# Eight of the twelve modulation products of a transformer kernel: split weights as the moving operand, or raw fp32 weights as the stationary one

**Profiler page.** One profiled execution on the slowest core, in us unless ns is written; L12 is line 12 of the kernel. 1 busy time (PEld: TensorE's weight loads), 2 busy tenths in 40 slices (PEclk: granted clock), 3 DMA queues, 4 the chain that ended last, 5 costly groups with the idle time before them and its releaser, 6 DMA issues. The chain is left out here.

```text
span 2070.5 us, 28323 instructions
## 1 busy us (share of the span) xinstructions
PE 1894.7 (92%) x10026; PEld 1607.4 (78%) x10026; DVE 1219.4 (59%) x1679; ACT 1066.8 (52%) x1520; POOL 71.5 (3%) x67
## 2 busy tenths in 40 slices
PE   5969998889999978989998989998989998998998
PEld 4858987778888848878877978876868886887886
DVE  6576655559989934455554755545555554445554
ACT  5434445457777725654444454445544444655443
POOL 0000000000000000010001010001010001001000
PEclk9879999979999989999998999999999998999999
DMA  9535553339989924345553545544346553334552
GB/s 354 108 103 176 184 158 121 129 109 374 370 314 373 374 77 154 112 147 188 185 180 125 189 162 186 182 152 152 106 139 203 186 189 124 121 115 158 185 182 72
DMA packets 104176, 373.55 MB, mean 180 GB/s; under 512 B 12952, under 2 KB 13408, under 8 KB 104082
## 3 DMA queue, kind: packets, MB, share of 16 engines
q1 hardware_dynamic: 100866, 362.29, 51.1%
q0 software_dynamic: 3216, 9.97, 2.2%
HBM read 369.06 MB, written 3.15 MB: 180 GB/s over the span
## 5 line engine op out<-in xcount | busy, mean ns | idle before, releaser
L655 DVE TENSOR_TENSOR s_wlo<-s_raw,s_whi 128x1024 fp32r<-128x1024 f32 x670 | 805.5, 1223 | 557.9 <-ACT s_whi L648 555.1
L648 ACT CAST s_whi<-s_raw 128x1024 fp32r<-128x1024 f32 x684 | 705.8, 1051 | 632.4 <-PE work L1201 417.7
L1201 PE MATMUL work<-s_whi,s_xth 128*128 128x512 f32 x928 | 373.0, 402 | 31.3 <-DVE s_wlo L655 14.5
L1201 PE MATMUL work<-s_wlo,s_xth 128*128 128x512 f32 x928 | 364.6, 393 | 0.0
L1201 PE MATMUL work<-s_whi,s_xtl 128*128 128x512 f32 x928 | 364.2, 392 | 0.0
L1201 PE MATMUL acc<-s_whi,s_oth 128*128 128x512 f32 x768 | 302.9, 394 | 20.2 <-DVE s_otl L1874 20.2
L1201 PE MATMUL acc<-s_wlo,s_oth 128*128 128x512 f32 x768 | 301.3, 392 | 0.0
L1201 PE MATMUL acc<-s_whi,s_otl 128*128 128x512 f32 x768 | 301.2, 392 | 0.0
L1201 PE MATMUL work<-s_xth,s_whi 128*128 128x256 f32 x800 | 237.6, 297 | 4.6 <-issue 2.3
L1201 PEld LDWEIGHTS work<-s_whi,s_xth 128*128 128x128 f32 x928 | 175.6, 189 | 77.8 <-issue 22.8
L1201 PE MATMUL work<-s_xtl,s_whi 128*128 128x256 f32 x800 | 233.6, 292 | 0.0
(11 more groups left out here) (258 smaller groups left out, 1729.6 us busy)
## 6 DMA issues: line engine op xcount, KB each, us to landing
s_raw<-in_weights SPq DMA_DIRECT2D x684, 512.0 KB, 4.1
s_gb<-in_brow POOLq DMA_DIRECT2D x12, 512.0 KB, 4.8
bias_rows<-s_arena POOLq DMA_DIRECT2D x1, 2048.0 KB, 46.4
s_h<-in_x SPq DMA_DIRECT2D x1, 1024.0 KB
s_arena<-bias_rows POOLq DMA_DIRECT2D x2, 512.0 KB, 5.0
out<-s_h SPq DMA_DIRECT2D x2, 512.0 KB, 2.6
s_cst<-in_cst SPq DMA_DIRECT2D x1, 964.0 KB
s_arena<-bias_rows POOLq DMA_DIRECT2D x2, 256.0 KB, 4.0
```

The source lines that it names most:

```text
L648: act.copy(whi[:, k % SPL, :], raw[:, k % RAW, :]).then_inc(hi_made, 1)
L655: eng.tensor_tensor(wlo[:, k % SPL, :], raw[:, k % RAW, :], whi[:, k % SPL, :].bitcast(F32), ALU.subtract).then_inc(lo_made, 1)
L1201: return pe.matmul(o, lhs, rhs, start=start, stop=stop, **kw)
```

**Timings so far.**

- median of 3 runs: 2073.63 us (2071.73 to 2073.86)
- profiled execution, its own time: 2072.4 us
- its span: 2070.5 us
- mean granted clock of TensorE: 0.96
- TensorE busy: 1894.7 us (92%)
- TensorE weight loads: 1607.4 us (78%)
- VectorE busy: 1219.4 us (59%)
- ScalarE busy: 1066.8 us (52%)
- mean DMA rate: 180 GB/s

**Reference program.**

```python
c_act = jax.nn.silu(c)                              # (1, 1024)
mod = (c_act @ w_mod[l] + b_mod[l])[:, None, :]     # (1, 1, 6 * 1024)
sh1, sc1, g1, sh2, sc2, g2 = jnp.split(mod, N_MOD, axis=-1)
h = rms_norm(x, norm1_w[l]) * (1.0 + sc1) + sh1     # x: (1, 256, 1024)
x = x + g1 * token_mixer(h, ...)                    # projections of h, a gated delta rule, attention
h = rms_norm(x, norm2_w[l]) * (1.0 + sc2) + sh2
x = x + g2 * hier_moe(h, ...)
```

**Patch.** Modulations 0 to 3 and 6 to 9 become `cmod`. Their tiles are not cast or subtracted: each 128 x 128 block of the raw fp32 tile is the stationary operand, and one column of the activated conditioning vector (`CC[:, 1, ...]`, fp32) moves. Eight products a tile, 32 a modulation, write columns of a bank of the accumulator `ACC`, in the form that `modcols` needs; the reductions go, and it adds the bias only. The ring of raw slots now holds two kinds of tiles, "plain" ones, released by TensorE, and "split" ones. The load of x moves ahead of the constants, and a new step, `rescale`, takes x's mean squares, scaling and transposes out of `norm` 0 and puts them ahead of modulation 3; `norm` 0 only reads the banks. Modulations 4, 5, 10 and 11 stay as they were. The diff is cut to its core.

```diff
     def mod(n):
-        add("mod", n, 1, 4)
+        if n // 2 % 3 == 2:
+            add("mod", n, 1, 4)
+        else:
+            add("cmod", n)
         add("modcols", n)
 
     add("cond")
-    add("mod", 0, 1, 4)
+    mod(0)
     add("params", None, 1)
-    add("modcols", 0)
-    for n in range(1, 4):
-        add("mod", n, 1, 4)
-        add("modcols", n)
-    add("norm", 0, 4)
+    mod(1)
+    mod(2)
+    add("rescale", 0, 4)
+    mod(3)
+    add("norm", 0)
...
-            def load_tile(k):
-                if k >= RAW:
-                    sp.wait_ge(lo_made, k - RAW + 1)
-                sp.dma_start(raw[:, k % RAW, :], wall[k]).then_inc(loaded[k % RAW], 16)
+            def load_tile(d):
+                if d >= RAW:
+                    kind, n = slots[d - RAW]
+                    sp.wait_ge(plain_used if kind == "plain" else lo_made, n + 1)
+                sp.dma_start(raw[:, d % RAW, :], wall[d]).then_inc(loaded[d % RAW], 16)
...
+                elif s.name == "rescale":
+                    act.wait_ge(load_x, 16)
+                    act.wait_ge(x_lo, 1)
+                    for t in range(NT):
+                        mean_sq_h(t, 0)
...
+                elif s.name == "cmod":
+                    pe.wait_ge(act_chain, 1)
+                    for j in range(4):
+                        d = s.d + j
+                        pe.wait_ge(loaded[d % RAW], 16 * (d // RAW + 1))
+                        for c in range(8):
+                            kc, m = divmod(c, 4)
+                            ins = mm(ACC[:, s.r // 4 % 4, m:m + 1], raw[:, d % RAW, c * P:c * P + P],
+                                     CC[:, 1, 2 * j + kc:2 * j + kc + 1], j == 0 and c == 0, j == 3 and kc == 1,
+                                     skip_group_check=True)
+                        ins.then_inc(plain_used, 1)
-                elif s.name == "norm":
-                    for t in range(NT if a < 2 else 0):
+                elif s.name in ("norm", "rescale"):
+                    if s.name == "norm" and a == 0:
+                        u -= 4
+                    for t in range(NT if s.name == "rescale" or a == 1 else 0):
...
-                        for i in range(4):
-
-                            ins = dve.tensor_tensor_reduce(
-                                JUNK[:, i, :], bank(u)[:, i * P:i * P + P], IDENT, 1.0, 0.0,
-                                ALU.mult, ALU.add, accum_out=mc[:, i:i + 1])
-                        free(ins, u)
-                        done_wait(dve, u)
-                        bm = COLP[:, R_BM + 8 * sec + 4 * half:][:, 0:4]
-                        link(dve.tensor_tensor(mc, mc, bm, ALU.add))
...
+                        for n in (0, 1) if a == 1 else (a,):
+                            half = n % 2
+                            r = mod_s.r // 4 - (a - n)
+                            dve.wait_ge(plain_used, 4 * r + 4)
+                            mc = MODC[:, 4 if kind else 2 * j, 4 * half:4 * half + 4]
+                            bm = COLP[:, R_BM + 8 * sec + 4 * half:][:, 0:4]
+                            link(dve.tensor_tensor(mc, ACC[:, r % 4, 0:4], bm, ALU.add))
```

More of the change, by code:

```diff
@@ L67, in __init__ @@
         self.name, self.arg, self.nu, self.nk = name, arg, nu, nk
-        self.u = self.k = 0
+        self.u = self.k = self.d = self.r = 0
+        self.nr = 4 if name == "cmod" else 0
         self.sb = 0
@@ L220, in schedule @@
         add("post", ("ffn", layer))
-    u = k = 0
+    u = k = d = r = 0
     for s in st:
-        s.u, s.k = u, k
+        s.u, s.k, s.d, s.r = u, k, d, r
         u += s.nu
         k += s.nk
+        r += s.nr
+        d += s.nk + s.nr
         if s.name == "norm":
@@ L314, in weight_tiles @@
     for s in steps:
-        if s.name == "mod":
+        if s.name in ("mod", "cmod"):
             out += tile_n(i["w_mod"][0], 512 * s.arg)
@@ L406, in build @@
     NUNITS = sum(s.nu for s in steps)
+    slots, place = [], []
+    for s in steps:
+        for j in range(s.nr):
+            slots.append(("plain", s.r + j))
+        for j in range(s.nk):
+            place.append(len(slots))
+            slots.append(("split", s.k + j))
     wall, out = aps["weights"], aps["out"]
@@ L524, in build @@
         ACC = ctx.enter_context(nc.psum_tensor("acc", [P, 4, 512], F32))
-        load_c, load_const, load_rest = sem("load_c"), sem("load_const"), sem("load_rest")
+        load_c, load_x, load_const, load_rest = sem("load_c"), sem("load_x"), sem("load_const"), sem("load_rest")
+        plain_used = sem("plain_used")
         loaded = [sem(f"loaded{i}") for i in range(RAW)]
@@ L572, in build @@
         N_UPDATES = sum({"res1": 1, "post": 1, "res2": 2}.get(s.name, 0) for s in steps)
-        NCONST, NREST = 3, 6
+        NCONST, NREST = 3, 5
         @block.sync
@@ L580, in load @@
                     sp.dma_start(dst, src).then_inc(signal, 16)
-            def load_tile(k):
-                if k >= RAW:
-                    sp.wait_ge(lo_made, k - RAW + 1)
-                sp.dma_start(raw[:, k % RAW, :], wall[k]).then_inc(loaded[k % RAW], 16)
+            def load_tile(d):
[3 more added lines that the diff above has]
+                sp.dma_start(raw[:, d % RAW, :], wall[d]).then_inc(loaded[d % RAW], 16)
             load(CC[:, 0, :], aps["c"].rearrange("b (k p) -> p (b k)", p=P), load_c)
-            for k in range(4):
-                load_tile(k)
+            for d in range(4):
+                load_tile(d)
+            load(H[:], aps["x"].rearrange("b (t p) d -> p (b t) d", p=P), load_x)
             load(PR[:, 0, :], aps["prows"][0:ROWS1, :], load_const)
@@ L592, in _ @@
             load(CST[:], aps["cst"], load_const)
-            for k in range(4, 12):
-                load_tile(k)
+            for d in range(4, 8):
+                load_tile(d)
             for dst, src in (
-                (H[:], aps["x"].rearrange("b (t p) d -> p (b t) d", p=P)),
                 (SROW[:], aps["srow"].partition_broadcast(P)),
@@ L601, in _ @@
                 load(dst, src, load_rest)
[L602 to L609, removed]
+            first = max(d for d in range(len(slots)) if slots[d][0] == "plain") + RAW + 1
+            first += (len(slots) - first) % RAW
+            for d in range(8, first):
+                load_tile(d)
+            with sp.Fori(0, (len(slots) - first) // RAW) as it:
+                for d in range(first, first + RAW):
+                    sp.wait_ge(lo_made, it * RAW + (slots[d - RAW][1] + 1))
+                    sp.dma_start(raw[:, d % RAW, :], wall[it * RAW + d]).then_inc(loaded[d % RAW], 16)
             for t in range(NT):
@@ L641, in make_hi @@
         def make_hi(k, it=None, per=None):
-            act = nc.scalar
+            act, d = nc.scalar, place[k]
             nr = 0 if it is None else it * (16 * per["tiles"] // RAW)
-            act.wait_ge(loaded[k % RAW], 16 * (k // RAW + 1) + nr)
+            act.wait_ge(loaded[d % RAW], 16 * (d // RAW + 1) + nr)
             if k >= SPL:
                 tile_wait(act, k - SPL, it, per)
-            act.copy(whi[:, k % SPL, :], raw[:, k % RAW, :]).then_inc(hi_made, 1)
+            act.copy(whi[:, k % SPL, :], raw[:, d % RAW, :]).then_inc(hi_made, 1)
         def make_lo(k, it=None, per=None, eng=None):
@@ L654, in make_lo @@
             eng.wait_ge(hi_made, n + (k + 1))
-            eng.tensor_tensor(wlo[:, k % SPL, :], raw[:, k % RAW, :],
+            eng.tensor_tensor(wlo[:, k % SPL, :], raw[:, place[k] % RAW, :],
                               whi[:, k % SPL, :].bitcast(F32), ALU.subtract).then_inc(lo_made, 1)
@@ L709, in _ @@
                 n = roots.get(s.name, 0)
+                if s.name == "rescale":
+                    n = 2
                 if s.name == "norm":
-                    n = {0: 2, 2: 1, 6: 1, 8: 1}.get(s.arg, 0)
+                    n = {2: 1, 6: 1, 8: 1}.get(s.arg, 0)
                 if s.name == "post" and s.arg != ("ffn", 3):
@@ L718, in _ @@
                 for _ in range(n):
-                    inv_sqrt({"dtok": 16, "dnorm": 8, "norm": 1 if s.arg == 0 else NT}.get(s.name, 1))
+                    inv_sqrt({"dtok": 16, "dnorm": 8, "norm": NT}.get(s.name, 1))
                 if s.name == "norm":
@@ L868, in _ @@
                     if j == 0:
-                        act.wait_ge(load_rest, 16 * NREST)
-                        for t in range(NT):
-                            mean_sq_h(t, 0)
+                        u -= 4
                     for q in range(4 if j < 2 else 0):
@@ L1350, in _ @@
                     norm_u = None if a == 0 else s.quads if a >= 2 else [u, u + 1, u + 2, u + 3]
-                    if norm_u is None:
+                    if norm_u is None and s.name == "norm":
                         nx += 4
@@ L1987, in _ @@
                     free(dve.tensor_copy(COLP[:], bank(u)[:, 0:ROWS1 + ROWS2]), u)
+                    params_u = u
                     dve.memset(REL[32:33, :], 1.0).then_inc(rel_set, 1)
@@ L2002, in _ @@
                     mod_u = u
```

(35 more changed lines are left out.)

**Predicted.** TensorE's order of work was taken as the bound, with casts, subtractions and reductions saved off engines that were not. From 2073.6 us, +17 in the opening and +25 in the inversion gave 2116 us, range 2092 to 2132.

**After the run.** The edit cost 2.9% of the run time.

| | kernel before | changed kernel |
|---|---|---|
| median | 2072.68 us (2070.71 to 2073.86) | 2133.87 us (2133.46 to 2134.07) |
| profiled execution, its own time | 2072.4 us | 2133.76 us |
| its span | 2070.5 us | 2132.1 us |
| mean granted clock of TensorE | 0.96 | 0.952 |

The ratio is 1.0289, with a 95% interval of 1.0272 to 1.0305: the change costs 61 us. The forecast was 2116 us with 2132 us as its upper end, so the time lies 2 us above the range.

What follows compares the result with a forecast made beforehand.

Steps and rivals of the forecast that it cites:

- The clock: Column modulations: 64 passes each, 0.125 us at the high clock or 0.22 at 1.2 GHz; opening four at 14 us, inversion's 10 us.
- The step from the modulations to the first projection: Opening: the first projection matmul comes 3 us after the opening work ends at 67 us, so at 70 against 52.8.
- The inversion: Four modulations there at 10 us against 5.5, some 2.5 us slower work behind, less 0.6 us waits: +6.4 each, +25 in all.
- the 17 us of the sum: Opening: four modulations of 14 us, parameters and x's transposes bring the first projection to 70 against 52.8 us, +17 us.
- The transposes ahead of the fourth modulation: Opening: x's transposes ahead of the fourth modulation hide the 9 us chain, counted inside the opening's sum.
- The other side: One-column products hold 2.4 GHz: first projection about 43 us, inversion +7 us, kernel 2070 us; chances faster 0.07, within 0.2% 0.08.

**Why the prediction was right in direction and too small.**

**Main cause, shown.** The changed kernel is 61 us slower (2133.9 against 2072.7 us). The largest part is TensorE's clock: with one moving column a product, the granted clock falls in the inversion from 1.00 to 0.50 (1.2 GHz) although TensorE is busy throughout, the passes of the opening go at the same slow spacing (0.213 us), and a modulation takes 9 to 11 us in the inversion and 13.7 us in the opening, where split weights took 5.7 us in the inversion. With 128 copies of the column moving through the same weights it takes 7.3 us at a clock of 1.00, the first projection comes 17.4 us earlier, and the kernel drops to 2108.4 us. The second part is a wait of TensorE for ScalarE in the inversion, 19.1 us in all; with two tiles cast ahead instead of four it is gone and the kernel takes 2115.8 us. The third is 6 us in the opening, where the first projection's tiles are cast too late; the trace shows them, the kernel's time alone doesn't (2130.1 us with the tiles cast early). With all three mended the kernel takes 2074.7 us, 1.0011 of the kernel before (0.9995 to 1.0027).

**The clock: right.** The step was that 32 fp32 products of one column are 64 passes (one matmul record each), at 0.125 us at the high clock and 0.22 at the low one, and that the clock would not hold. Measured were 0.114 us (with 128 columns, clock 1.00; one column goes at the same pace while the clock is 1.00) and 0.213 us, 13.65 us a modulation in the opening (14 forecast), 9.97 us as the mean of the four in the inversion (10 forecast), and modulations that end at 67.13 us (67 forecast). That last agreement is partly luck: the forecast left out two waits of TensorE, 1.26 and 1.95 us, and put the start at 6.5 us where it was 5.23, and each modulation 0.4 us too long. The Trainium skill, "TensorE: Matmul & The Clock Gate", section "LDWEIGHTS (loading the stationary operand)", puts a load at P/1.2 ns, with P its columns, which makes an estimate of 107 ns for 128. The spacing of the passes, 0.114 us at a clock of 1.00, is near it, and the 0.213 us at 0.50 is twice it.

**The step from the modulations to the first projection: wrong, 3 us forecast and 9.16 us measured.** It assumed that the projection's weights would be ready, as they were before. The casts ahead belonged to the modulation's step and went with it, so four casts stood behind all of x's work on ScalarE. With these tiles cast before the fourth modulation, the first projection came after 2.92 us, at 70.09 us; 70 us was forecast. Only 3.5 us of those 6.2 were left at the end of the inversion's fourth level.

**The inversion: +25 us forecast, 39.3 us measured, and this took the time out of the range.** The sum had the longer modulations (4.3 us each measured, 4.5 forecast) and the slow work behind them (1.7 us each measured on the product that follows, 2.5 forecast for all of it). The step that failed is the term it did not have, TensorE's wait for ScalarE: it was put at nothing, because 32 casts and subtractions left ScalarE and VectorE, which were not the bound. It measured 19.1 us over three levels (7.75, 5.73 and 5.63). ScalarE works in order here. A cast four tiles ahead needs a raw slot that the modulation holds until TensorE is done with it, and the emptying of the inversion's banks stood behind that cast, for 17.11 us at modulation 6. Without the wait, with two tiles cast ahead, the kernel took 2115.8 us, the very forecast; that is partly luck, as the levels then cost 19.3 us and not 25, and the opening still more than the 17 us of the sum. (The windows from which TensorE was read as 95% busy give 96%.) The Trainium skill, "TensorE: Matmul & The Clock Gate", section "Architectural detail: the array is 16× 32×32, not 1× 128×128", says that ScalarE's queue is strict FIFO and that TensorE alone may pull a weight load ahead; the trace agrees, with an idle ScalarE and a finished product waiting behind one cast.

**The transposes ahead of the fourth modulation: wrong.** Moving x's mean squares, scaling and transposes ahead of it was said to hide a chain of 9 us, as a part of the sum (in the kernel before, TensorE waited 8.16 us for the scaled x). With them put back behind it (one run), the first projection came at 76.32 us against 76.29: on the path of the changed kernel they hide nothing. ScalarE was idle by then, and TensorE waited only 3.52 us for x.

**The other side.** "One-column products hold 2.4 GHz" did not happen. That case was put at 2070 us, with the first projection at 43 us, and this was wrong as well: with 128 columns moving, which holds the high clock in the modulations, and the rest unchanged, the first projection came at 58.86 us and the kernel was 1.7% slower than before. The way to no change needs the order of the casts mended too, in the opening and in the inversion.

**What to carry to other kernels.**

Price a product with few moving columns at TensorE's low clock, for itself and for what follows, unless a row of the same kind shows otherwise; being busy did not hold the clock here. It fell from 1.00 to 0.50 under products with 1 moving column, and in the kernel before under products with 8; through 7 us of products with 36 columns it stayed at 0.50. When a stage stops using a ring's helper work, look for what that helper did for the next stage, and for any in-order engine whose next instruction now waits on a slot that the long stage holds: taking 1 us casts off an engine that was not the bound made its next work 17 us late. Count a look-ahead in slots of the ring, not in tiles of one kind.

**What the runs showed of the hardware.**

- Moving 128 columns instead of one through the same fp32 weights cost TensorE nothing at a given clock (3.00 us at a granted clock of 1.00 hold 28 weight loads either way; the first 16 passes of the opening took 3.55 us with one column and 3.51 us with 128) and raised the granted clock from 0.61 (over modulation 6) to 1.00: 7.31 us for 64 passes against 11.37 us.
- In the opening the granted clock's column reads 1.00 in windows where passes go at 0.213 us, the spacing that goes with 0.50 further on (window of the changed kernel below). The spacing is what was used there.

```profile
30.00:40.00 10.00, 10.00 (x48) 10.00 (x49) 0.16 (x1) 0.00 (x0) 0.00 (x0) 1.00 0.54 200
```

- The time saved in the work that a wait follows can go into the wait: with modulations of 7.31 us instead of some 10, TensorE waited 24.7 us for ScalarE instead of 19.1.
